# Interleaving the softmax heads of an attention with its projections, and moving eight modulation tiles, in a float32 kernel on one core

## The diff under test

Tiles 12 to 15 are no longer planned in attention. The first feed-forward sums tiles 12 to 19 in the places of 16 to 23, and tiles 20 to 23 are planned in retention, one ahead of `rv[3]`, `rg[0]`, `rg[1]` and `rg[2]`, with their sums on DVE between the splits of `rv[3]` to `rg[3]`. The modulation is taken in four sets instead of three, so there is one more `ada_rows`, and `ada_reduce` of a set is in the first feed-forward and one in `ro`. In attention, three ropes and the first scores come before the last stick-breaking heads, the projection `av[1]` is cut into its rows, with scores and a turn between them, and the first unit of `ao[0]`, which needs only the stick-breaking heads, is begun before the softmax values are formed. The softmax outputs go from PSUM straight to the rounded and the rest part (`soft_high`, `soft_low`), in three groups instead of two. Apart from that, ACT's exponent of the router waits for `r_mask` itself and not for a second semaphore `r_top`. The diff, with small declarations left out:

```diff
@@ -51,8 +51,8 @@
 BIAS_ROUND = 6
-ADA_SETS = (range(0, 12), range(12, 16), range(16, 24))
-ADA_SUMS = len(ADA_SETS[2])
+ADA_SETS = (range(0, 12), range(12, 16), range(16, 20), range(20, 24))
+ADA_SUMS = 8
 ADA_WIDTH = 12
@@ -301,10 +301,10 @@
                     t.freed = [("early_sum", DC * (SUMMED.index(i) + 1))]
-                elif i < ADA_SETS[2].start:
+                elif i < ADA_SETS[1].start:
                     t.freed = [("ada_product", products_of(i + 1))]
                 else:
-                    t.freed = [("ada_sum", DC * (i - ADA_SETS[2].start + 1))]
+                    t.freed = [("ada_sum", DC * (i - ADA_SETS[1].start + 1))]
                 ada.append(t)
@@ -387,12 +387,10 @@
         a_outs += plan_groups(1)
+        rope_groups += plan_groups(2)
         av.append(plan.block([(qkv_w, 2 * D + 512, 512)], token=True))
-        rope_groups += plan_groups(2)
         plan.stop()
-        ada_tiles(len(ADA_SETS[1]))
-        ada_group = plan_groups(1)[0]
-        b_outs = plan_groups(2)
+        b_outs = plan_groups(3)
         ao = [plan.block([(a["att_w_o_2"][0], 512 * i, 512)], token=True, by_half=i == 1) for i in range(2)]
@@ -419,9 +417,15 @@
         rk = [plan.block([(ret_w, D + 512 * i, 512)]) for i in range(2)]
-        rv = [plan.block([(ret_w, 2 * D + 512 * i, 512)], token=True) for i in range(4)]
+        rv = []
+        for i in range(4):
+            if i == 3:
+                ada_tiles(1)
+            rv.append(plan.block([(ret_w, 2 * D + 512 * i, 512)], token=True))
         rg, ret_turn = [], []
         for i in range(RH):
+            if i < 3:
+                ada_tiles(1)
             rg.append(plan.block([(ret_w, 4 * D + 512 * i, 512)]))
...
@@ -692,7 +698,10 @@
         s_h = [split("h0", big(6), x_high[:, :, :], x_low[:, :, :], True)]
-        s_attn2 = split("attn2", attn2, x_high[:, :, :], x_low[:, :, :])
+        attn2_high, attn2_low = split_big(6), split_big(7)
+        split("attn2", attn2[:, 0:4, :], attn2_high[:, 0:4, :], attn2_low[:, 0:4, :], whole=True)
+        s_attn2 = attn2_high, attn2_low, None
+        soft_chunks = (slice(4, 6), slice(6, 7), slice(7, 8))
         s_h += [split("h1", big(6), x_high[:, :, :], x_low[:, :, :], True), split("h2", big(6), x_high[:, :, :], x_low[:, :, :], True)]
@@ -1006,9 +1015,9 @@
-            def token(b, x, ready=None, units=(0, 1, 2, 3, 4, 5)):
-
-                steps = [(b.units[k], i) for k in units if k < len(b.units) for i in range(TT)]
+            def token(b, x, ready=None, units=(0, 1, 2, 3, 4, 5), rows_of=range(TT), evacuated={}):
+
+                steps = [(b.units[k], i) for k in units if k < len(b.units) for i in rows_of]
                 if b.by_half and b.units[-1] is steps[-1][0]:
@@ -1024,6 +1033,8 @@
                             pe.wait_ge(sem("x_split"), x[2])
+                        if i == 0 and kk in evacuated:
+                            wait_evac(pe, evacuated[kk])
                         if i == 0 and ready is not None:
...
@@ -1531,38 +1543,32 @@
             rope_swap(1)
+            rope_swap(2)
             feature(ak[1], s_h[0], units=(1,))
+            soft_scores(0)
             sb_out(2)
             sb_out(3)
-            token(av[1], s_h[0], units=(0,))
-            rope_swap(2)
+            soft_scores(1)
             rope_swap(3)
-            token(av[1], s_h[0], units=(1,))
-            first_chunks, last_chunks = range(0, DC // 2), range(DC // 2, DC)
-            soft_scores(0)
-            open_group(ada_group)
-            ada_product(12, first_chunks)
-            soft_scores(1)
-            ada_product(12, last_chunks)
+            token(av[1], s_h[0], units=(0,), rows_of=(0,))
+            soft_turn(0)
+            token(av[1], s_h[0], units=(0,), rows_of=(1,))
             soft_scores(2)
-            ada_product(13)
-            soft_turn(0)
-            ada_product(14, first_chunks)
+            token(av[1], s_h[0], units=(1,), rows_of=(0,))
+            soft_scores(3)
+            token(av[1], s_h[0], units=(1,), rows_of=(1,))
+            soft_turn(1)
+            split_ready("attn2")
+            token(ao[0], s_attn2, units=(0,), rows_of=(0,))
             soft_out(0)
-            soft_scores(3)
-            ada_product(14, last_chunks)
-            soft_turn(1)
-            ada_product(15, first_chunks)
+            soft_turn(2)
             soft_out(1)
-            ada_product(15, last_chunks)
-            soft_turn(2)
+            soft_turn(3)
             soft_out(2)
-            soft_turn(3)
-            ada_reduce(1)
+            token(ao[0], s_attn2, units=(0,), rows_of=(1,))
             soft_out(3)
-            split_ready("attn2")
-            for b in ao:
-                token(b, s_attn2)
+            token(ao[0], s_attn2, units=(1,), evacuated={4: b_outs[0], 6: b_outs[1], 7: b_outs[2]})
+            token(ao[1], s_attn2)
@@ -1575,6 +1581,8 @@
                         ada_rows(0)
+                    if layer == 0 and i == 8:
+                        ada_reduce(1)
                 ready = ("ff_hidden", layer * (FC // 2), 2)
@@ -1620,7 +1628,7 @@
             token(rv[1], s_h[2])
-            pe.wait_ge(sem("ada_in"), 1)
+            pe.wait_ge(sem("ada_in"), 2)
             pe.wait_ge(sem("ret_rot"), 2)
@@ -1639,7 +1647,10 @@
                     gate_rows(2)
-            token(ro[0], ret_split, ("ret_split", 0, 4))
+            ada_rows(2)
+            token(ro[0], ret_split, ("ret_split", 0, 4), units=(0,))
+            ada_reduce(3)
+            token(ro[0], ret_split, ("ret_split", 0, 4), units=(1, 2, 3))
             token(ro[1], ret_split, ("ret_split", 0, 4))
...
@@ -1967,7 +1978,7 @@
             turn_out(t_2, 1)
-            act.wait_ge(sem("r_top"), 1)
+            act.wait_ge(sem("r_mask"), 1)
             for i in range(TT):
@@ -2055,6 +2066,8 @@
                     hidden_high(layer, i - 1)
+                if layer == 0 and i == 8:
+                    ada_take(1)
                 wide_in(gate)
...
@@ -2157,26 +2170,26 @@
             sb_in(1)
-            copy_tokens(av[1:], v2[:, :, 512:1024])
             soft_exp(0)
-            soft_exp(1)
-            soft_turned(0)
             for g in a_outs:
                 wait_evac(act, g)
-            split_high("attn2", which=(0,))
+            split_high("attn2")
+            soft_exp(1)
+            high_until(units_of(ao[0])[0])
+            soft_turned(0)
+            high_until(units_of(ao[0])[1])
             soft_exp(2)
+            copy_group(av[1].groups[0], v2[:, 0, 512:1024])
+            copy_group(av[1].groups[1], v2[:, 1, 512:1024])
+            soft_exp(3)
             soft_turned(1)
-            high_until(units_of(ao[0])[0])
-            soft_exp(3)
+            high_until(units_of(ao[1])[0])
             soft_turned(2)
-            ada_take(1)
-            soft_in(0)
+            soft_high(0)
             soft_turned(3)
-            soft_in(1)
-            for g in b_outs:
-                wait_evac(act, g)
-            split_high("attn2", which=(1,))
-            high_until(units_of(ao[0])[1])
+            soft_high(1)
+            soft_high(2)
+            high_until(units_of(ao[1])[1])
             first_squares(ao)
@@ -2239,6 +2252,7 @@
                     gate_row_in(2)
+            ada_take(3)
             high_until(units_of(ro[0])[-1])
...
@@ -2967,23 +2979,32 @@
             rope(1)
+            rope(2)
             low_until(units_of(av[1])[1])
-            rope(2)
-            rope(3)
             soft_mask(0)
...
             soft_scale(0)
+            rope(3)
+            soft_scale(1)
+            split_low("attn2")
             soft_mask(2)
-            soft_scale(1)
+            low_until(units_of(ao[0])[0])
             soft_mask(3)
             soft_scale(2)
-            split_low("attn2", (0,))
+            low_until(units_of(ao[0])[1])
             soft_scale(3)
-            low_until(units_of(ao[0])[0])
-            split_low("attn2", (1,))
-            ada_in(1)
-            wait_evac(dve, ada_group)
-            scales(2)
+            low_until(units_of(ao[1])[0])
+
+            def soft_low(k):
+
+                dve.wait_ge(sem("b_high"), k + 1)
+                src = bank[b_outs[k] % BANKS][:, 0:T if k else 2 * T].rearrange("p (c t) -> p c t", t=T)
+                V.tensor_tensor(attn2_low[:, soft_chunks[k], :], src, attn2_high[:, soft_chunks[k], :].bitcast(F32),
+                                ALU.subtract).then_inc(evac[b_outs[k] % BANKS], 1)
+
+            for k in range(3):
+                soft_low(k)
+            low_until(units_of(ao[1])[1])
@@ -3051,6 +3072,9 @@
                     g = b.groups[1]
+                    if layer == 0 and i == 9:
+                        ada_in(1)
+                        scales(2)
                     if layer == 0 and i:
...
@@ -3141,13 +3162,21 @@
                                 ALU.mult).then_inc(sem("ret_inner"), 1)
-            low_until(units_of(rv[3])[1])
+            for n in units_of(rv[3]):
```

(53 more changed lines are left out.)

6 lines of the change are left out of this document (3 added, 3 removed).

## What the kernel has to compute

```python
def ada_mod(c, w, b):
    m = jax.nn.silu(c) @ w + b
    return jnp.split(m[:, None, :], 6, axis=-1)
...
for layer in range(DEPTH_2):
    shift_m, scale_m, gate_m, shift_f, scale_f, gate_f = ada_mod(c, ada_w[layer], ada_b[layer])
    h = modulate(rms_norm(x, norm_gains[layer, 0]), shift_m, scale_m)
    y = attn_hybrid_mixer(...) if layer % 2 == 0 else retention_mixer(...)
    x = x + gate_m * y
    h = modulate(rms_norm(x, norm_gains[layer, 1]), shift_f, scale_f)
    x = x + gate_f * swiglu(h, ffn_w_gate_up[layer], ffn_w_down[layer])
```

## Where the time went without the edit

| | us |
|---|---|
| runs | 2104.59, 2110.61, 2112.29 (median 2110.61) |
| profiled execution, its own time | 2108.61 |
| span in its trace | 2105.9 |
| PE busy in the span | 2030.6 (96%) |
| DVE, ACT busy | 1113.5 (53%), 711.3 (34%) |
| mean granted clock of PE | 0.993 of full speed |

### Profiler output for the unedited kernel

One profiled execution on the slowest core, in us unless ns is written; L12 is line 12 of the kernel. 1 busy time (PEld: TensorE's weight loads), 2 busy tenths in 40 slices (PEclk: granted clock), 3 DMA queues, 4 the chain that ended last, 5 costly groups with the idle time before them and its releaser, 6 DMA issues.

```text
span 2105.9 us, 28528 instructions
## 1 busy us (share of the span) xinstructions
PE 2030.6 (96%) x11536; PEld 1341.0 (64%) x11536; DVE 1113.5 (53%) x1731; ACT 711.3 (34%) x938; POOL 3.1 (0%) x10
## 2 busy tenths in 40 slices
PE   8999999999999999999999999899999999999998
PEld 7999998853333333333333333397788898888887
DVE  6998888642221222222222221376798776556664
ACT  4334555421111111111111111264654453545543
POOL 0000000000000000000000000000000000000000
PEclk9999999999999999999999999999999999999999
DMA  9554769999999999999999999945588755444552
GB/s 340 186 178 164 280 216 362 369 389 417 429 427 428 427 429 429 429 429 428 428 429 429 429 429 428 409 154 179 184 282 284 266 191 194 152 168 160 191 177 82
DMA packets 183275, 652.80 MB, mean 310 GB/s; under 512 B 6768, under 2 KB 72304, under 8 KB 157968
## 3 DMA queue, kind: packets, MB, share of 16 engines
q1 hardware_dynamic: 183184, 651.47, 79.2%
HBM read 650.40 MB, written 1.05 MB: 309 GB/s over the span
## 4 chain that ended last, share of the span: by engine, by line
PE 74%; DMA 22%; DVE 2%; ACT 1%; issue 1%; SPq 0%; DVEq 0%; ACTq 0%
DMA ring<-w_down 20%; PE front L982 19%; PE front L1031 15%; PE front L1282 10%; PE pair L1310 7%; PE front L1003 5%; PE pair L1003 2%; PE front L1005 2%; PE front L940 2%; PE pair L1350 2%; PE pair L1262 1%; PE pair L1005 1%; PE front L1292 1%; DMA ring<-w_in 1%; PE front L1047 1%
## 5 line engine op out<-in xcount | busy, mean ns | idle before, releaser
L2277 DVE TENSOR_TENSOR ring_low<-ring,w_high 128x2048 fp32r<-128x2048 f32 (+1 forms) x179 | 404.6, 2265 | 146.4 <-ACT w_high L1666 145.8
L1282 PE MATMUL front<-ring,arena 128*64 128x512 f32 x1808 | 403.1, 595 | 9.8 <-DMA ring<-w_gu 9.6
L1666 ACT ACTIVATE w_high<-ring 128x2048 fp32r<-128x2048 f32 (+1 forms) x179 | 338.0, 1893 | 170.3 <-PE front L1031 74.5
L982 PE MATMUL front<-x_parts,w_high 128*128 128x256 f32 x2048 | 374.0, 285 | 11.1 <-DVE ring_low L2477 9.1
L2773 DVE TENSOR_TENSOR arena<-front,par 128x512 f32<-128x512 f32 x64 | 44.0, 687 | 619.5 <-PE front L1292 619.5
L982 PEld LDWEIGHTS front<-x_parts,w_high 128*128 128x128 f32 x2048 | 321.0, 193 | 15.9 <-issue 12.6
L1282 PEld LDWEIGHTS front<-ring,arena 128*64 128x64 f32 x1808 | 125.8, 137 | 277.8 <-issue 244.2
L982 PE MATMUL front<-x_parts,ring_low 128*128 128x256 f32 x1024 | 290.3, 284 | 0.0
L1310 PE MATMUL pair<-ring,arena 128*64 128x512 f32 x864 | 195.2, 597 | 26.7 <-DMA ring<-w_down 26.7
L1031 PE MATMUL front<-w_high,arena_r 128*128 128x512 f32 x672 | 208.5, 390 | 0.7 <-DVE ring_low L2277 0.7
L982 PEld LDWEIGHTS front<-x_parts,ring_low 128*128 128x128 f32 x1024 | 197.1, 193 | 0.0
(11 more groups left out here) (373 smaller groups left out, 2397.5 us busy)
## 6 DMA issues: line engine op xcount, KB each, us to landing
ring<-w_gu SPq DMA_DIRECT2D x113, 2048.0 KB, 23.6
ring<-w_down SPq DMA_DIRECT2D x57, 2048.0 KB, 25.4
ring<-ffn_w_gate_up SPq DMA_DIRECT2D x44, 1024.0 KB, 7.6
ring<-ada_w SPq DMA_DIRECT2D x20, 2048.0 KB, 8.1
ring<-ret_w_in SPq DMA_DIRECT2D x12, 2048.0 KB, 8.0
ring<-w_in SPq DMA_DIRECT2D x10, 2048.0 KB, 7.9
arena<-w_gu SPq DMA_DIRECT2D x10, 2048.0 KB, 14.2
ring<-ffn_w_down SPq DMA_DIRECT2D x8, 2048.0 KB, 7.8
```

The lines of the kernel that those rows point to most:

```text
L982: mm = pe.matmul(acc_bank[:, ch * T:(ch + 1) * T], w[:, k, ch * P:(ch + 1) * P], xs[:, kk, :], start=kk + ch + n == 0, stop=kk == b.kc - 1 ...
L1282: mm = pe.matmul(bank[b][64 * o:64 * o + 64, :], xgT[:, k // 4, k % 4, :], gu_cols(b_in, j, D * o + 512 * b), start=k == 0, stop=k == DC - 1)
L1666: nc.scalar.activation(high_part(u), raw_part(u), ACT.Copy).then_inc(sem("w_high"), 1)
L2277: V.tensor_tensor(low_part(u), raw_part(u), high_part(u).bitcast(F32), ALU.subtract).then_inc(sem("w_low"), 1)
```

## On the chip

The edit hardly moved the run time (+0.38%).

| | before | after |
|---|---|---|
| runs, median us (lowest to highest) | 2109.99 (2104.59 to 2112.29), 14 runs | 2116.36 (2114.95 to 2121.83), 14 runs |
| profiled execution, its own time | 2108.61 | 2120.64 |
| span | 2105.9 | 2118.9 |
| DVE busy | 1113.5 | 1134.8 |

The ratio is 1.0038 (95%: 1.0030 to 1.0047): a little slower, within the 0.5% that the prediction takes for no change. The forecast was 2114.3.

What follows compares the result with a forecast made beforehand. The prediction took TensorE (PE), busy nearly everywhere, to bound the kernel. From a median of 2110.6 us, attention -14.5, feed-forward +0.8 and retention +19.4 summed to +5.7, giving 2114.3 us, with an eight-in-ten range of 2099 to 2122.

Steps and rivals of the forecast that it cites:

- Attention: From `sb_out(0)` to the end of `ao`: 14.5 us shorter, bounds 11.5 to 18.1.
- the three waits: Attention: PE waits 1.4 us at `soft_turn(2)`, 0.9 at `soft_turn(3)`, 0.8 at the second row of `ao[0]`.
- the list of what goes out: Attention: products 8.3 us, reduction 1.7, waits 4.4, low clock 3.7 go; 18.1 us in all.
- The walk through the new order: Attention: following PE's new order with old durations finds 3.1 us of waits and `ao` ending 14.5 us earlier.
- The feed-forward: First feed-forward: one more reduction on PE costs 0.8 us; loads, DVE sums and slots stay as they were.
- Retention: Retention: 19.4 us later, 1.8 us of PE work included; bounds 1.8 to 26 us.
- the links forecast: Retention's ring: loads wait for sums to free tiles, so `rg[1]` to `rg[3]` come late; `ro`'s second unit 19.4 us later.
- the new tiles are hidden: Rival in retention: every load lands before its use, costing 1.8 instead of 19.4 us; 2096.7 us total; chance 0.12.
- the clock falls in attention too: Rival in attention: 1.2 GHz for 5.5 to 9 us costs 3 to 4.5 us; 2117 to 2119; chance 0.15.
- Half hidden: Rival in retention: shorter first links, `rg[2]` and `rg[3]` cost 8 to 14 us; 2103 to 2109; chance 0.15.
- Worse: Rival: DVE and ACT queues delay each other; retention loses over 25 us or attention gives under 8; 2121 up; chance 0.13.
- `r_mask` for `r_top`: Ahead of the expert stage: ACT's exponent starts a semaphore hop sooner; worth nothing, at most 0.1 us either way.

Runs made afterwards that it cites:

- e8: From e5, with the attention's softmax copies put ahead of the last exponent on ACT and of weight splits: 2095.28 us, ratio 0.9937 to the kernel before.
- e4: Kernel before, in its old order, with modulation tiles 12 to 15 neither loaded nor multiplied: 2110.53 us, ratio 1.0022 to the kernel before.
- e1: Changed kernel with modulation tiles 20 to 23 neither loaded nor summed: 2098.27 us, ratio 0.9955 to the kernel before.
- e5: Changed kernel, whole computation, with tiles 20 to 23 at other ring places and their sums begun earlier on DVE: 2097.51 us, ratio 0.9951 to the kernel before.
- e0: Changed kernel once more, no edit, on the chip of the second set: 2118.72 us, ratio 1.0049 to the kernel before.
- e7: Changed kernel with its ring order kept and only the sums moved earlier on DVE: 2103.25 us, ratio 0.9979 to the kernel before.
- e3: Changed kernel with the 32 sums done from tokens in SBUF and tiles 20 to 23 not loaded: 2097.94 us, ratio 0.9957 to the kernel before.

## Looking back

### Why the prediction was right, point by point

- **Attention, -14.5 forecast, -14.2 measured.** No modulation product is left there, the stretch is 58.9 us (58 to 59 forecast), and the three waits are the ones named: 1.2, 0.8 and 0.5 us for 1.4, 0.9 and 0.8. e8 shows that their causes were named rightly too: taken away, 2.5 us of attention go. But the list of what goes out must not be read as separate gains. In the kernel before, products, waits and low clock were one stretch set by the softmax chain: without the products alone it stays 73 to 74 us (e4), and with the new order and no products it is 58.9 (e1). The walk through the new order is what made the number come out; the 8.3 us of products by themselves are worth nothing. Neither the new order with the products left in nor its parts one by one were tried, so how the 14.2 us divide among them stays open.
- **The feed-forward, +0.8 forecast, +0.9 measured.**
- **Retention, +19.4 forecast, +20.0 measured,** and by the links forecast. The changed program reaches `ada_rows(1)` 7.15 us earlier than the one before, so forecast times less 7.15 are to be compared with SP's issues, which answer to the earlier trace rows: A22 1798.5, A23 1826.2, `rg[3]` 1848.5.

```profile
1798.54 0.37 SPq L778 DMA_DIRECT2D ring<-ada_w  x1
1800.59 0.37 SPq L778 DMA_DIRECT2D ring<-ret_w_in  x1
1826.64 0.37 SPq L778 DMA_DIRECT2D ring<-ada_w  x1
1827.05 22.54 SPq L778 DMA_DIRECT2D ring<-ret_w_in  x2
```

  They are 1798.54, 1826.64 and, by the chain, 1849.23. PE's idle time ahead of the second half of `rg[1]` is 3.4 us (some 4 forecast) and ahead of `rg[2]` 6.5 (7.7 forecast), after which the clock is 0.50, as forecast, and back at 1.00 within `rg[2]`, so that `rg[3]` is late by its load alone. The clock also fell in `rg[1]`, which the walk did not have: 0.50 from 1829.4 to 1832.4, so that its second half took 7.3 us instead of 5.8. It cost nothing more, since PE then waited for the load of `rg[2]` anyway. `rg[3]` starts at 1861.44, forecast 1860.5. The other misses along the way, up to 1.2 us, were not followed further.
- **The rivals.** That the new tiles are hidden is refuted for this order (20.0 against 1.8 us) and true for another: in e5 the same tiles and sums cost the 2.0 us of their PE work. The Trainium skill (Perfetto Trace Analysis, Identifying Performance Opportunities, Optimization Strategy) says that interleaving regimes may improve a kernel. Here that hangs on the order: retention with the moved tiles is 2.0 us longer in e5 and 20.0 in the changed kernel, and the two differ only in the places of loads and sums. That the clock falls in attention too is refuted by its 1.00. Half hidden, with 8 to 14 us, did not occur either, as retention lost 20.0. "Worse" did not occur: retention lost less than 25 us, and attention gave more than 8.
- **The sum.** The median lies 2.1 us over the forecast, which was made against a profiled execution of before that ran 1.4 us under its own median of 14 runs. Between the medians lie +6.4 us for the +5.7 forecast. No term of the sum stands for the time ahead of attention, which alone added 6.1 us between the two profiled executions. How much of it is in the medians isn't known, so that their coming within 0.7 us of the sum may be luck; what bears the prediction out is the stages in the traces.
- **`r_mask` for `r_top`** was not tried by itself, so that its price of nothing stays unproved; it acts just where the clock differs between executions (last section).

### What to carry to other kernels

When loads go through a ring in order, a tile's cost is not its bytes but who gives it up, and when: write out for each load which earlier tile it waits for and behind which instruction of which engine that tile's last reader stands; here the same four tiles cost 18 us or nothing. Work that PE does between the steps of a dependent chain may be free, and taking it out may then be worth nothing or less: here it gained only together with an order that puts other products, which had to be done anyway, in the gaps. On the engines that serve such a chain in order, the short copy that PE waits for goes ahead of the long step that nobody waits for yet.

### What the runs showed of the hardware that was not expected

Around the start of the expert stage, PE's clock falls to 1.2 GHz for a while in each of the profiles, but not for the same length. Windows of the changed kernel, and of the same kernel profiled again (e0):

```profile
440.00:450.00 10.00, 8.12 (x40) 4.13 (x33) 7.97 (x39) 1.61 (x4) 0.00 (x0) 0.67 1.03 437
450.00:460.00 10.00, 9.31 (x32) 3.03 (x32) 2.09 (x10) 0.60 (x1) 0.00 (x0) 0.64 0.61 228
```
```profile
440.00:450.00 10.00, 9.86 (x37) 3.86 (x36) 7.14 (x31) 1.35 (x4) 0.00 (x0) 0.50 0.98 396
450.00:460.00 10.00, 9.31 (x32) 4.11 (x33) 3.63 (x23) 0.96 (x2) 0.00 (x0) 0.59 0.55 233
```

In the kernel before, the same two windows have 0.86 and 1.00:

```profile
440.00:450.00 10.00, 8.68 (x48) 4.02 (x42) 9.19 (x45) 2.21 (x5) 0.00 (x0) 0.86 1.00 424
450.00:460.00 10.00, 10.00 (x48) 3.31 (x46) 0.75 (x3) 0.00 (x0) 0.00 (x0) 1.00 1.00 424
```

The first attention starts at 1440.39 and 1441.27 in those two executions, at 1434.29 before, and at 1436.45 in e7, whose program differs from the changed one only in where 32 sums stand in retention. Some 20 us further on, 5.5 of the 6.1 us between the changed kernel and the one before have come about, as the same products of the expert stage show (first of before, then of the changed kernel):

```profile
462.77 1.72 PE pair L1262 x8
```
```profile
468.23 1.72 PE pair L1274 x8
```

So up to some 6 us arise in this place, where the clock is low for longer. One edit acts just there: without `r_top`, ACT's exponent and DVE go on a step sooner. It can't be the cause alone, as the runs e1, e3, e5 and e8 have it too and start attention at 1434.66 to 1435.75, e4 without it at 1435.97; whether it has a part in it was not tried. Both executions of the changed kernel are at the upper end of its times (2120.64 and 2121.75 us). Why it falls at different places was not settled.
